# Final norm with tokens on partitions, the residual turned during the last projection, y in four transfers

### What is the reference?

```python
def peer_ffn(x_n, w_q, subkeys, u_tab, v_tab):
    ...
        act = jax.nn.gelu(jnp.einsum('nd,nhkd->nhk', xt, u_tab[e], preferred_element_type=jnp.float32))
        return jnp.einsum('nhk,nhkd->nd', (g * act).astype(xt.dtype), v_tab[e])
...
        hp = hp + peer_ffn(rmsnorm(hp, ln_ffn[l]), *pw)
        hd = hd + peer_ffn(rmsnorm(hd, ln_ffn[l]), *pw)
...
    y_prompt = rmsnorm(hp, ln_final)
    y_sample = rmsnorm(hd, ln_final)
```

### What was edited?

The final norm is computed with tokens on partitions and features along the free axis, in a tile XT (2 blocks of 128 tokens by 1024) and, for the 32 samples, XTS. TensorE turns the residual X by 24 transposes during the last projection: 8 of 32 sample tokens and 8 of the second block of prompt tokens after tile 3, 8 of the first block after tile 7; they go to PSUM banks 0 to 3 and ScalarE copies them out. Ahead of the last four tiles TensorE computes the samples' rows from ACC and sel (two products of 512 columns), VectorE adds them to XTS, ScalarE squares them with a running sum, and XTS is scaled and stored. After the last tile VectorE adds banks 4 to 7 to XT, half by half, ScalarE squares each part with its sum, and VectorE scales by the inverse root and the gain row, which is loaded as a 128x1024 array GROW during the projection. Each of the four parts of y is stored as it is ready. The copies to YT, the turns of YT, the products with ones and the [128, 288] root, reciprocal and scalings of the last norm are gone. Layer 0 is as before. The declarations of semaphores are left out below.

```diff
@@ -208,6 +208,10 @@
         WH = [at(f"WH{b}", NX + 3 * D + SEQ * b, [P, SEQ], F32R) for b in range(2)]
         WL = [at(f"WL{b}", NX + 3 * D + 2 * SEQ + SEQ * b, [P, SEQ], F32R) for b in range(2)]
         YT = at("YT", R0, [P, 2, D])
+        GROW = at("GROW", R0, [P, D])
+        XTS = at("XTS", R0 + D, [NSAMP, D])
+        XT = at("XT", KON, [P, 2, D])
+        FS = at("FS", KON + 3512, [P, 4, 4])
 
 
         PAGEW = 2 * LAT + PAGE
@@ -361,9 +370,14 @@
                             sp.wait_ge(used, i * (SLOTS * rate) + value)
                             load(i * SLOTS + t0 + s, s)
                 before = phase
-            sp.wait_ge(y_fin, 1)
-            sp.dma_start(o["y"], X[:]).then_inc(out_dma, 16)
-            sp.wait_ge(out_dma, 16 * 5)
+            sp.wait_ge(ys_fin, 1)
+            sp.dma_start(o["ys"], XTS[:]).then_inc(out_dma, 16)
+            for k in range(4):
+                nb, half = divmod(k, 2)
+                sp.wait_ge(y_fin, k + 1)
+                cols = slice(half * 512, (half + 1) * 512)
+                sp.dma_start(o["y"][:, nb, cols], XT[:, nb, cols]).then_inc(out_dma, 16)
+            sp.wait_ge(out_dma, 16 * 9)
 
 
         @block.tensor
@@ -531,13 +545,40 @@
                                                start=first and n == 0, stop=last and n == 2, skip_group_check=True)
                         mm.then_inc(mm_done, 1)
 
+                def turn_x(nb):
+                    for half in range(2):
+                        for c in range(4):
+                            mm = pe.transpose(ps[2 * nb + half][:, c * P:(c + 1) * P],
+                                              X[:, 4 * half + c, nb * P:(nb + 1) * P], ident[:])
+                    mm.then_inc(xt_done, 1)
+
                 for s in range(SLOTS):
                     v_tile(0, s, s == 0, False)
-                with pe.Fori(1, P // SLOTS - 1) as i:
+                if l == 1:
+                    pe.wait_ge(h_late, LATE * 2)
+                    for half in range(2):
+                        for c in range(4):
+                            mm = pe.transpose(ps[half][0:NSAMP, c * P:(c + 1) * P], X[:, 4 * half + c, SEQ:TOK], ident[:])
+                    mm.then_inc(xts_done, 1)
+                    turn_x(1)
+                    for s in range(SLOTS):
+                        v_tile(1, s, False, False)
+                    pe.wait_ge(xts_ready, 2)
+                    turn_x(0)
+                with pe.Fori(1 + l, P // SLOTS - 1) as i:
                     for s in range(SLOTS):
                         v_tile(i, s, False, False)
+                if l == 1:
+                    pe.wait_ge(xt_ready, 4)
+                    pe.wait_ge(row_used, 2 * SLOT_STEPS * 2)
+                    for half in range(2):
+                        mm = pe.matmul(ps[half][0:NSAMP, :], sel[:], ACC[:, half * 512:(half + 1) * 512],
+                                       start=True, stop=True)
+                    mm.then_inc(ys_done, 1)
                 for s in range(SLOTS):
                     v_tile(P // SLOTS - 1, s, False, s == SLOTS - 1)
+                if l == 1:
+                    return
 
                 pe.wait_ge(row_used, 2 * SLOT_STEPS * (l + 1))
                 pe.wait_ge(yt_act, 2 * l + 1)
@@ -775,7 +816,6 @@
             pe.wait_ge(proj_evac, EVAC["w_o"])
             add_and_norm("w_o", AO, None, 5)
             experts(1)
-            norm(6)
 
 
         @block.scalar
@@ -910,10 +950,43 @@
                 v_tile(0, 2)
                 v_tile(0, 3)
                 act.wait_ge(h_late, LATE * (l + 1))
-                v_tiles(1, SA_TILE // SLOTS)
+                if l == 0:
+                    v_tiles(1, SA_TILE // SLOTS)
+                else:
+                    act.dma_start(GROW[:], a["gfin"]).then_inc(grow_in, 16)
+                    for t in range(SLOTS, 4 * SLOTS):
+                        v_tile(t // SLOTS, t % SLOTS)
+                        if t in (5, 6):
+                            act.wait_ge(xts_done, 1)
+                            act.activation(XTS[:, (t - 5) * 512:(t - 4) * 512], ps[t - 5][0:NSAMP, :], ACT.Copy)\
+                                .then_inc(xts_ready, 1)
+                        if t >= 12:
+                            nb, half = divmod(t - 12, 2)
+                            act.wait_ge(xt_done, 2)
+                            act.activation(XT[:, nb, half * 512:(half + 1) * 512], ps[2 * nb + half][:], ACT.Copy)\
+                                .then_inc(xt_ready, 1)
+                    v_tiles(4, SA_TILE // SLOTS)
                 act.wait_ge(row_used, 2 * SLOT_STEPS * l + SLOT_STEPS)
                 act.activation(SA[:], SA[:], ACT.Gelu_apprx_tanh).then_inc(act_done, 1)
-                v_tiles(SA_TILE // SLOTS, P // SLOTS)
+                v_tiles(SA_TILE // SLOTS, P // SLOTS - l)
+                if l == 1:
+                    for s in range(SLOTS):
+                        v_tile(P // SLOTS - 1, s)
+                        if s == 2:
+                            act.wait_ge(zs_ready, 1)
+                            act.activation(rows[2][0:NSAMP, :], XTS[:], ACT.Square, accum_out=FS[0:NSAMP, 2, 0:1])\
+                                .then_inc(zs_sum, 1)
+                    act.wait_ge(zs_ms, 1)
+                    act.activation(FS[0:NSAMP, 2, 1:2], FS[0:NSAMP, 2, 1:2], ACT.Sqrt).then_inc(zs_root, 1)
+                    for k in range(4):
+                        half, nb = divmod(k, 2)
+                        cols = slice(half * 512, (half + 1) * 512)
+                        act.wait_ge(z_added, k + 1)
+                        act.activation(rows[2 + nb][:, cols], XT[:, nb, cols], ACT.Square,
+                                       accum_out=FS[:, half, nb:nb + 1]).then_inc(z_sum, 1)
+                    act.wait_ge(z_ms, 1)
+                    act.activation(FS[:, 3, 0:2], FS[:, 3, 0:2], ACT.Sqrt).then_inc(z_root, 1)
+                    return
                 act.wait_ge(mm_done, SPLIT[f"v{l}"] + 2 * P)
                 for half in (1, 0):
                     act.activation(YT[:, 0, half * 512:(half + 1) * 512], ps[4 + 2 * half][:], ACT.Copy).then_inc(yt_act, 1)
@@ -1097,7 +1170,6 @@
             act.activation(AO[:, :, SEQ:TOK], ps[0][:, 0:SEQ].rearrange("p (k n) -> p k n", n=NSAMP), ACT.Copy)\
                 .then_inc(proj_evac, 1)
             experts(1)
-            square(6, X, lambda c: act.wait_ge(x_ready, DC + c + 1), order=CHUNK_ORDER)
 
 
         @block.vector
@@ -1341,6 +1413,33 @@
                         dve.scalar_tensor_tensor(ACC[:], rows[b][:], SA[:, k:k + 1], ACC[:], ALU.mult, ALU.add)\
                             .then_inc(row_used, 1)
 
+                def last_tokens():
+
+                    dve.wait_ge(zs_sum, 1)
+                    dve.tensor_scalar(FS[0:NSAMP, 2, 1:2], FS[0:NSAMP, 2, 0:1], 1.0 / D, EPS, ALU.mult, ALU.add)\
+                        .then_inc(zs_ms, 1)
+                    dve.wait_ge(zs_root, 1)
+                    link(dve.reciprocal(FS[0:NSAMP, 2, 2:3], FS[0:NSAMP, 2, 1:2]))
+                    dve.wait_ge(grow_in, 16)
+                    dve.scalar_tensor_tensor(XTS[:], XTS[:], FS[0:NSAMP, 2, 2:3], GROW[0:NSAMP, :], ALU.mult, ALU.mult)\
+                        .then_inc(ys_fin, 1)
+                    for k in range(4):
+                        half, nb = divmod(k, 2)
+                        cols = slice(half * 512, (half + 1) * 512)
+                        dve.wait_ge(mm_done, SPLIT["v1"] + 2 * P - 1 + half)
+                        dve.tensor_tensor(XT[:, nb, cols], XT[:, nb, cols], ps[4 + 2 * half + nb][:], ALU.add)\
+                            .then_inc(z_added, 1)
+                    dve.wait_ge(z_sum, 4)
+                    link(dve.tensor_tensor(FS[:, 3, 0:2], FS[:, 0, 0:2], FS[:, 1, 0:2], ALU.add))
+                    dve.tensor_scalar(FS[:, 3, 0:2], FS[:, 3, 0:2], 1.0 / D, EPS, ALU.mult, ALU.add).then_inc(z_ms, 1)
+                    dve.wait_ge(z_root, 1)
+                    link(dve.reciprocal(FS[:, 3, 2:4], FS[:, 3, 0:2]))
+                    for k in range(4):
+                        nb, half = divmod(k, 2)
+                        cols = slice(half * 512, (half + 1) * 512)
+                        dve.scalar_tensor_tensor(XT[:, nb, cols], XT[:, nb, cols], FS[:, 3, 2 + nb:3 + nb], GROW[:, cols],
+                                                 ALU.mult, ALU.mult).then_inc(y_fin, 1)
+
                 dve.wait_ge(lo_ready, SPLIT[f"v{l}"])
                 rows_at = [ROW_TILE + (SA_TILE - 5 - ROW_TILE) * n // SLOT_STEPS for n in range(SLOT_STEPS)]
                 rows_at += [SA_TILE + 2 + (P - 7 - SA_TILE) * n // SLOT_STEPS for n in range(SLOT_STEPS)]
@@ -1351,6 +1450,15 @@
                     for n in range(2 * SLOT_STEPS):
                         if rows_at[n] == t:
                             row(n)
+                    if l == 1 and t == P - 3:
+                        dve.wait_ge(ys_done, 1)
+                        for half in range(2):
```

(21 more changed lines are left out.)

### What did one profiled run look like?

One profiled execution on the slowest core, in us unless ns is written; L12 is line 12 of the kernel. 1 busy time (PEld: TensorE's weight loads), 2 busy tenths in 40 slices (PEclk: granted clock), 3 DMA queues, 4 the chain that ended last, 5 costly groups with the idle time before them and its releaser, 6 DMA issues.

```text
span 2068.2 us, 40571 instructions
## 1 busy us (share of the span) xinstructions
PE 2007.0 (97%) x12978; PEld 1789.0 (86%) x12978; DVE 1431.6 (69%) x3285; ACT 968.8 (47%) x1955; POOL 895.5 (43%) x736
## 2 busy tenths in 40 slices
PE   7999999999999999999998999999999999999997
PEld 5789999999998888887665589999999998888886
DVE  4443997677768887886315244996777768877886
ACT  2635557444445555554114235556444445555554
POOL 0036998766672111220000056998766662112220
PEclk9999999999999999999999999999999999999999
DMA  4343555444449987885825043555444458988882
GB/s 156 102 165 129 183 183 182 154 142 140 138 144 319 314 306 258 298 292 203 327 85 203 33 160 131 186 184 179 147 142 140 138 179 309 315 288 275 294 294 104
DMA packets 117413, 409.50 MB, mean 198 GB/s; under 512 B 14658, under 2 KB 15842, under 8 KB 116322
## 3 DMA queue, kind: packets, MB, share of 16 engines
q1 hardware_dynamic: 94752, 333.75, 45.6%
q0 software_dynamic: 18432, 67.12, 10.9%
q10 hardware_dynamic: 4162, 7.82, 1.0%
HBM read 406.84 MB, written 1.66 MB: 198 GB/s over the span
## 4 chain that ended last, share of the span: by engine, by line
PE 60%; issue 24%; POOL 14%; DMA 1%; POOLq 0%; DVE 0%; ACTq 0%; ACT 0%; DVEq 0%
PE ps L530 32%; POOL lo L1593 14%; PE ps L438 7%; PE ps L439 7%; PE ps L437 7%; PE ps L506 6%; DMA wg<-in_wg 1%; POOLq L1592 0%; PE ps L382 0%; DVE X L1120 0%; POOLq L1597 0%; PE ps L553 0%; ACTq L922 0%; DVE RT L1116 0%; ACTq L924 0%
## 5 line engine op out<-in xcount | busy, mean ns | idle before, releaser
L1593 POOL TENSOR_TENSOR lo<-raw,hi 128x512 fp32r<-128x512 f32 x576 | 743.6, 1294 | 490.6 <-ACT hi L818 446.8
L818 ACT ACTIVATE hi<-raw 128x512 fp32r<-128x512 f32 x1088 | 654.3, 624 | 490.7 <-PE ps L439 490.6
L437 PE MATMUL ps<-XH,hi 128*128 128x256 f32 x2048 | 584.6, 285 | 0.7 <-POOL lo L1593 0.7
L438 PE MATMUL ps<-XL,hi 128*128 128x256 f32 x2048 | 581.0, 284 | 0.0
L439 PE MATMUL ps<-XH,lo 128*128 128x256 f32 x2048 | 577.5, 282 | 0.0
L530 PE MATMUL ps<-hi,WH 128*128 128x512 f32 x1024 | 398.3, 389 | 0.0
L530 PE MATMUL ps<-hi,WL 128*128 128x512 f32 x1024 | 398.3, 389 | 0.0
L530 PE MATMUL ps<-lo,WH 128*128 128x512 f32 x1024 | 398.3, 389 | 0.0
L437 PEld LDWEIGHTS ps<-XH,hi 128*128 128x128 f32 x2048 | 390.5, 191 | 1.1 <-POOL lo L1593 1.1
L438 PEld LDWEIGHTS ps<-XL,hi 128*128 128x128 f32 x2048 | 388.8, 190 | 0.0
L439 PEld LDWEIGHTS ps<-XH,lo 128*128 128x128 f32 x2048 | 384.5, 188 | 0.0
(11 more groups left out here) (268 smaller groups left out, 2267.3 us busy)
## 6 DMA issues: line engine op xcount, KB each, us to landing
raw<-in_stream SPq DMA_DIRECT2D x592, 512.0 KB, 3.3
pg<-in_pool SPq DMA_DIRECT2D x64, 320.0 KB, 5.4
SK<-in_sk ACTq DMA_DIRECT2D x2, 1024.0 KB, 8.3
X<-in_x SPq DMA_DIRECT2D x1, 1152.0 KB, 5.8
out_y<-X SPq DMA_DIRECT2D x1, 1152.0 KB, 4.2
wg<-in_wg ACTq DMA_DIRECT2D x1, 1024.0 KB, 10.5
rows<-in_u_rows,SE POOLq DMA_INDIRECT x64, 5.1
rows<-in_v_rows,SE POOLq DMA_INDIRECT x64, 5.3
```

Source lines behind the costliest of these rows:

```text
L437: pe.matmul(ps[s][:, 0:n], h, xh[:, c, 0:n], start=c == 0, stop=False)
L438: pe.matmul(ps[s][:, 0:n], h, xl[:, c, 0:n], start=False, stop=False)
L818: act.activation(hi[k % 4][:], raw[s][:, half * HALF:(half + 1) * HALF], ACT.Copy)\
L1593: pool.tensor_tensor(lo[k % 4][:], raw[k // 2][:, half], hi[k % 4][:].bitcast(F32), ALU.subtract)\
```

### How long did it take before?

| what | us |
| --- | --- |
| time, median of 3 runs | 2069.66 (2068.74 to 2070.76) |
| profiled execution, span | 2068.2 |
| TensorE busy | 2007.0 (97%) |
| VectorE busy | 1431.6 (69%) |
| ScalarE busy | 968.8 (47%) |
| 2000 to 2052 us: TensorE busy | 51.12 of 52.00 |
| 2052 us to the end: TensorE busy | 4.66 of 16.20 |
| mean share of the DMA engines, 1900 to 2000 us | 0.86 |

### What happened to the run time?

New time over old: 0.9973, so close to no change.

| kernel | median us | before, same comparison | ratio, 95% interval |
| --- | --- | --- | --- |
| changed | 2063.08 (2062.54 to 2065.74) | 2068.96 | 0.9973 [0.9964, 0.9983] |

The changed kernel is faster by 0.27% (0.17 to 0.36%), 5.9 us. TensorE is busy for 2004.5 us of a span of 2062.2 us; VectorE 1429.2, ScalarE 971.0.

A forecast was written before the change was run, and what follows sets the result against it. TensorE was taken to pace the last projection, followed by a serial tail. From 2069.66 us, a tail shorter by 10.0 us and 4.8 us of added TensorE work gave 2064.5 us, range 2061.5 to 2067.5.

The forecast's parts named there:

- the starting value: Time of the kernel before, 2069.66 us, from which the forecast subtracted 10.0 us and to which it added 4.8 us.
- TensorE paces the projection: Last projection: one 512-column product every 0.22 us, the last ending at 2048.50 us; whatever joins that queue is paid in full.
- The terms of the new tail: From the last product to the span's end: 6.2 us through the scalings plus 3.5 us for the store, 9.7 us.
- The fourth add: Last of four 128x512 adds from PSUM on VectorE, 0.69 us each; put to end 2.0 us after the last product.
- The last Square: ScalarE's final squaring in the new tail, 0.6 us, taken from its 128x512 copies.
- Mean, root and reciprocal: New tail's statistics on 128x2 numbers, 0.8 us with their hand-overs.
- scalings: Four scalings in the new tail at 0.69 us each, 2.8 us.
- store: Final 256 KB transfer of y: 2.8 us to land plus 0.7 us before and after it, 3.5 us.
- the price of the added TensorE work: Inside the projection: 24 transposes at 0.125 us, 3.0 us, plus products with sel, 1.8 us; together 4.8 us.
- The stalls named as the way to slower: TensorE standing 0.5 us at some twelve tiles, gain row delaying 1 to 2 us; with tail 3 us longer, 2075 us; slower 0.04.

### Why was the prediction right?

The prediction was 2064.5 us (2061.5 to 2067.5) with 0.60 on faster by over 0.2%; the kernel took 2063.08 us against 2068.96 us, ratio 0.9973 [0.9964, 0.9983]. Forecast were 5.2 us, measured 5.9 us. What had the 0.60 is only just met: the gain is 0.27%, and its interval reaches down to 0.17%. Of the 1.4 us between the forecast time and the measured one, 0.7 us is the starting value (2069.66 us, a median of three runs) and 0.6 us the tail.

**The main cause.** With tokens on partitions the sum of squares of a token comes out of ScalarE's Square itself as one number on each partition. That took out of the serial end the products with ones that summed over the partitions, and a root and a reciprocal over 288 columns. The products took 3.98 us in the chain, 3.0 us of it behind the last Square's end; the reciprocal alone took 1.95 us. From the end of the last Square to the first scaling 6.06 us became 0.87 us. The old kernel with only this stage cut short (one product with ones left of eight, statistics over 4 columns) had a tail of 15.36 us in place of 19.70 us, with its projection unchanged, and took 2064.69 us against 2068.85 us. So this stage alone gives over 4 us.

The second cause is the store in four parts. One transfer put back in the changed kernel lengthens its tail by 1.53 us in the profile; four in the old one shorten its tail by 2.01 us in the profile, though the timed runs did not tell that from no change (2067.96 us against 2068.85 us). The two causes together, 5.9 to 6.4 us, cover the whole gain (5.82 us from the projection's first product on). The rest of the tail's 10.61 us, 2.90 us up to the last Square and 0.78 us in the scalings, is read from the profiles and was not tested by itself; these 3.68 us are less than the 4.79 us by which the projection grew.

**Work put into the projection is paid in full.** The prediction said that TensorE paces the projection (one product every 0.22 us; measured 0.227 us) and put 4.8 us on 24 transposes and two products with sel. Measured: the projection is 4.79 us longer (352.95 against 348.16 us). With the same work issued twice it grew by another 4.30 us and the time went to 2067.78 us, ratio 0.9995 to the old kernel.

**So the turns' place brings nothing.** The prediction did not say this: it priced the added work inside the projection and not the same work behind it. With all of that work done after the last tile instead, the projection took 348.16 us again and the tail 13.70 us; 361.86 us together, against 362.04 us with the work inside, and the median was 2063.23 us. What the shorter tail gains by moving 4.6 us of work away, the projection gives back.

**The terms of the new tail,** forecast 9.7 us, measured 9.09 us. The fourth add was put to end 2.0 us behind the last product and ended 1.46 us behind it: the samples' root and scaling do stand ahead of the adds and set the first one's start, but they left VectorE at 2052.18 us, 0.9 us before the last product ended, so the first add and part of the second ran before that end. The last Square was put at 0.6 us; its sum was there 0.8 us behind the fourth add. Mean, root and reciprocal 0.8 forecast, 0.87 measured; scalings 2.8 and 2.74; store 3.5 and 3.22: 256 KB landed in 2.8 us, as allowed, and less was needed around it.

Luck is in the 0.87 us. The prediction's sum has no term for ScalarE's switch to the table with the root, which takes 1.28 us. Here the samples' root has brought it in before the last product ends; in the kernel with all that work behind the last tile the switch follows the last Square, and the same stage takes 1.76 us.

**The step that was off in its parts** is the price of the added TensorE work. A transpose was taken at 0.125 us from a stretch where it alternates with products of another shape; in a row of eight it is 0.109 us, so 2.61 us for 24 in place of 3.0. The 0.35 us by which the projection's own products got slower next to these groups (0.26 us of it behind the products with sel) were not in the sum and made good the difference. The total of 4.8 us was met by two errors that cancel.

**The stalls named as the way to slower did not come.** The prediction feared that the pieces added to ScalarE and VectorE and the gain row's load would make TensorE stand still. TensorE was busy in all 352.95 us of the projection; the copies of ScalarE (0.58 us each) and the samples' adds on VectorE fitted their idle time, and the gain row's load did not hold up the stream.

A fixed part and a part by size in a transfer also stand in the Trainium skill, page "DMA: Bandwidth & Descriptors", section "Anatomy of one DMA — SWDGE (gpsimd) path", for transfers on GpSimd's path: about 2.0 us plus the bytes at 436 GB/s. By that 256 KB would be an estimated 2.6 us and 1024 KB 4.4 us. The stores here go out by SyncE's queue, not by that path, and the traces have 2.8 and 4.3 us for them, within 0.2 us of these estimates.

### What carries over to other kernels?

Before moving work into an earlier stage, ask what paces that stage. If the engine that does the work is the one that is always busy there, the stage gets longer by all of it, and the move gains only what the serial end saves beyond that: here 4.61 us saved for 4.79 us paid, so nothing. At a serial end count the hand-overs and wide small steps. A layout in which the reduction runs along the free axis, so that it comes with the pass that squares, made the way from the last Square to the first scaling seven times shorter here (6.06 to 0.87 us), and 3.4 times (to 1.76 us) where the table switch stood in it. Store the output in parts as they are ready: only the last one's landing remains.

### What did the runs show of the hardware?

Rows of the kernel before:

```profile
2053.68 1.28 ACT L794 ACT_TABLE_LOAD   x1
2056.77 0.46 DVE L1114 TENSOR_SCALAR RV<-ps 128x288 f32<-128x288 f32 x1 [3.58 <-PE ps L382]
```

The reciprocal of 128x288 took 1.95 us, the scale and add of the same shape 0.46 us; of 128x2 it took 0.17 us, no more than the other operations of that size. The Trainium skill, page "VectorE: DVE Perf Modes", section "First, the fixed hardware budget", tells that it is done by iterated division with a repeat of 8. That the wide reciprocal took 4.2 times as long as a simple pass fits with that; a factor of 8 these rows do not show.

A switch of ScalarE's table cost 1.28 us in every run, and where the next operation's input was ready it began 0.02 us behind the switch. The switch costs only as much as something behind it waits for it. In the kernel before it ran beside the products with ones (start 2053.68 us) and cost nothing. With all work after the last tile it stood behind the last Square, and the way from there to the first scaling was 1.76 us in place of 0.87 us. In the changed kernel the samples' root brings it in at 2049.19 us, ahead of the last product's end; the chain does run through it, but the first add starts only a little later for it (an estimated 0.3 us for the samples' norm as a whole, from the adds' starts every 0.61 us: the third began about 0.3 us behind the last product). The Trainium skill, page "ScalarE: Activation LUTs", section "What ACT_TABLE_LOAD costs", has 1283 ns for the load, which agrees, and about 1380 ns of drain beside it, which no gap in these traces shows; here the measurement decides.
